# One-layer hybrid decoder on eight cores: new order of loads and first matmul tiles, early adds of squares, turned keys ahead of the query's sum

## The chip, the cores and the metric

The kernel runs on the eight cores of one Trainium2 chip, four to a die. There is no exchange between the cores: each computes 64 of the 512 output tokens and reads its own copy of the weights from memory. The time is the device time of the slowest core, in microseconds, as a median over runs. A profile is one further execution, recorded by the hardware on every core; its page shows the slowest core.

## What is computed

One layer over 16 meta tokens and 512 real ones, width 1024, in float32:

```python
hn = rms_norm(h, norm_mix_pre)
q_c, kv_c, k_pe, z, xbc, dt_raw = split_cols(hn @ w_in, IN_SPLITS)   # 384, 256, 64, 1024, 1536, 16 columns
attn = mla_group(q_c, kv_c, k_pe, ...)        # latent attention, 8 heads, rotary part of 64
ssm = ssd_group(z, xbc, dt_raw, ...)          # Mamba-2 mixer, 16 heads
mix = concatenate([rms_norm(attn), ssm]) @ w_out
h = h + rms_norm(mix, norm_mix_post)
h = h + rms_norm(conv_ffn(rms_norm(h), ...) , norm_ffn_post)         # 2816 wide, causal conv of width 3
```

`rms_norm` divides by the root of the mean square over the 1024 columns. The kernel multiplies x by w_in first and applies that factor to the product, so the sum of squares is wanted only after the first tiles.

## The kernel before

Every core lays x out transposed, 1024 columns as KD = 8 k tiles of 128 partitions, each 528 tokens wide (its own window of 66 at the end). The key, value and state channels need all 528 tokens; everything else only the window.

**Split tiles.** A product over all 528 tokens is made in a reduced float32 form, from two parts per operand. ScalarE's `upper(name)` (L547) rounds a weight block to its upper part, VectorE's `lower(name)` (L816) subtracts it from the block. For x, `x_parts(k)` on VectorE makes upper and lower part (L825, L829) for even k; for odd k ScalarE makes the upper part (`x_upper`, L558) and VectorE only the lower. `tile(name, ks)` on TensorE then issues, for each k and each half of 264 tokens, three matmuls (L1211 to L1213: upper by upper, upper by lower part of x, lower weight by upper x). With `follow=True` it waits for the lower part of that k tile of x. I call the six matmuls of one block and one k a piece; the opening has three blocks of eight pieces: `kd` (80 columns: rotary key and dt), `kv0` and `kv1` (128 latent columns each). Then come `B0`, `B1` and eight `xs` blocks.

**Order.** Each engine runs a program written out by hand in order, and waits on semaphores. SyncE issues all loads on one queue; `load(name)` takes the next weight block of a fixed stream (up to 4 KB by 128 partitions, 512 KB) into a ring of 17 places, waits until the block three ahead of it has landed, and where its place is taken until the matmuls of that block are done. Later loads wait in addition for points in TensorE's program, the last one at the end of the attention's values. x comes in five pieces (`X_CUTS`: k tile 0, 1, 2 and 3, 4 and 5, 6 and 7), `vec` holds all gains and biases. So in the opening the order of SyncE's program is the order of the queue.

**Squares.** ScalarE's `squares(k)` (L555) squares each k tile of x. VectorE adds the eight in three steps of 4, 2 and 1 tiles (L850, L852, L854; semaphore `s_sqadd`), and three matmuls with ones (L1244) spread the sum. ScalarE turns it into `rstd_b`, VectorE scales the tiles with it. `lower("B0")` stands behind the adds. The load into place 16 of the ring (block `uq4`) also waits for the adds, as it lies over the squares.

**Query's sum and turned keys.** After the query blocks and the blocks of the state's C part TensorE waits for `s_qsum` (VectorE's sum of squared query latents, L938), issues the sum over partitions (L1296), and then transposes the normed key latents, `kv_t` (made at L931), into eight 128 by 128 pieces (`turn`, L1200). Then it runs `tile("xs0", FRONT)`, two more transposes, four small matmuls (L1314 to L1317) and, behind a wait for `s_ktok` of 2 (both copies of the turned keys by ScalarE, L638 and L641), `query_chunk` (L1326). ScalarE's program from the query's sum on is: `rstd_q` (L550, L552), a table load (L612), three tanh, the two copies.

**Fillers.** `keep_busy(n, bank)` (L1228) issues n matmuls of ones with ones; the profile counts two for each. There are 20 ahead of the first piece, 4 behind it, and 8 ahead of the up projection, where TensorE needs the first two tiles of the new residual (`x2`, L1137, `s_x2`).

Of the kernel before, what the change touches and what calls it, by code (L numbers as in the profile page):

```python
# [9 lines left out]
ALU = mybir.AluOpType  # L10
# [11 lines left out]
WIN = OWN + HALO  # L22
# [123 lines left out]
def layer(nc, x_t, x_win, weights, vectors, skip, gains, cos, sin, rope_win, score_mask, y_t):  # L146
    with ExitStack() as ctx:
# [31 lines left out]
        ones = fixed("ones", [P, P])  # L179
# [215 lines left out]
        @block.sync  # L395
        def _(sp):
            def load(name):
                i = AT[name]
                h = home_at(i)
                if i >= QUEUED:  # L400
                    sp.wait_ge(*landed(STREAM[i - QUEUED][0]))
                if held(h, i):
                    sp.wait_ge(s_used, held(h, i)[-1] + 1)
                elif h == RING - 1:
                    sp.wait_ge(s_sqadd, 3)
                elif h == NORM_AT:
                    sp.wait_ge(s_kvt, KKV)
                    sp.wait_ge(s_mask, 1)
                elif h == QUERY_AT:
                    sp.wait_ge(*used("uq4"))  # L410
                elif h == LENT_AT:
                    sp.wait_ge(s_cb, 1)
                elif h == LENT_AT + 1:
                    sp.wait_ge(*used("uk1"))
                sp.dma_start(home[h][:, 0:STREAM[i][1]], weights[name]).then_inc(s_land[i % (QUEUED + 1)], 16)

            def load_x(c):
                a, b = X_CUTS[c]
                sp.dma_start(x32[:, a:b, :], x_t[:, a:b, :]).then_inc(s_x[c], 16)

            def load_table(out, table):
                sp.dma_start(out, table).then_inc(s_tab, 16)

            load("kd")
            load_x(0)
            sp.dma_start(vec[:, :], vectors).then_inc(s_vec, 16)
            load("kv0")
            load_x(1)
            load_x(2)
            load("kv1")  # L430
            load_x(3)
            load_x(4)
            load("B0")
            load_table(mask32[:, :], score_mask)
            load_table(rot_1[0:ROPE, :], cos)
            load_table(rot_1[ROPE:P, :], sin)
            load_table(rot_2[0:ROPE, :], sin)
            load_table(rot_2[ROPE:P, :], cos)
            load_table(skip_b[:, :], skip.broadcast_to([WIN, SH]))
            load_table(gain_rows[:, :], gains[0:1, :].rearrange("a (k p) -> (a k) p", p=P))  # L440
            for name, _, _ in STREAM[AT["B0"] + 1:LATE]:
                load(name)

            late = [name for name, _, _ in STREAM[LATE:]]
            sp.wait_ge(*used("xs5"))
            load(late[0])
            for name in late[1:15]:
                load(name)
            sp.wait_ge(s_st, XT)
            load(late[15])  # L450
            sp.wait_ge(s_y, 1)
            for name in late[16:20]:
                load(name)
            sp.wait_ge(s_S, RT)
            for name in late[20:26]:
                load(name)
            sp.wait_ge(s_ol, RT)
            for name in late[26:-12]:
                load(name)
            sp.wait_ge(s_x2, 4)  # L460
            for h in range(2):
                sp.dma_start(gain_l[h * OWN:(h + 1) * OWN, :],
                             gains[1:2, h * BANK:(h + 1) * BANK].broadcast_to([OWN, BANK])).then_inc(s_gain, 16)
            for name in late[-12:]:
                load(name)
            sp.wait_ge(s_yo, 1)
            sp.dma_start(y_t[:, 0:BANK], y_out[0:OWN, :]).then_inc(s_out, 16)
            sp.wait_ge(s_out, 32)
# [61 lines left out]
        def _(act):  # L530
# [10 lines left out]
            def upper(name):  # L541
                j = SPLIT_AT[name]
                w = STREAM[AT[name]][1]
                act.wait_ge(*landed(name))
                if j >= PARTS:
                    act.wait_ge(*used(SPLITS[j - PARTS]))
                sc.activation(whi[part_at(j)][:, 0:w], block_of(name), ACT.Copy).then_inc(s_hi, 1)  # L547
# [6 lines left out]
            def squares(k):  # L554
                sc.activation(sqk[:, k, :], x32[:, k, :], ACT.Square).then_inc(s_sq, 1)  # L555
# [4 lines left out]

            sc.preload_act_table_set("natural_log_exp_and_others")
            upper("kd")
            act.wait_ge(s_x[0], 16)
            squares(0)
            upper("kv0")
            act.wait_ge(s_vec, 16)
            act.wait_ge(s_x[1], 16)
            x_upper(1)
            squares(1)
            act.wait_ge(s_x[2], 16)  # L570
            x_upper(3)
            squares(2)
            squares(3)
            upper("kv1")
            act.wait_ge(s_x[3], 16)
            x_upper(5)
            squares(4)
# [224 lines left out]
        def _(dve):  # L802
# [10 lines left out]
            def lower(name):  # L813
                j = SPLIT_AT[name]
                dve.wait_ge(s_hi, j + 1)
                ve.tensor_tensor(lower_of(name), block_of(name), whi[part_at(j)][:, 0:STREAM[AT[name]][1]].bitcast(F32),  # L816
                                 ALU.subtract).then_inc(s_lo, 1)
# [4 lines left out]
            def x_parts(k):  # L822
                gain = vec[:, V_PRE + k:V_PRE + k + 1]
                if k % 2 == 0:
                    ve.tensor_scalar(xhi[:, k, :], x32[:, k, :], gain, None, ALU.mult).then_inc(s_xhi, 1)  # L825
                    dve.wait_ge(s_xhi, k // 2 + 1)
                else:
                    dve.wait_ge(s_xhia, k // 2 + 1)
                ve.scalar_tensor_tensor(xlo[:, k, :], x32[:, k, :], gain, xhi[:, k, :].bitcast(F32), ALU.mult,  # L829
                                        ALU.subtract).then_inc(s_xlo, 1)  # L830
# [5 lines left out]
            lower("kv0")  # L836
            dve.wait_ge(s_x[1], 16)
            x_parts(1)
            dve.wait_ge(s_x[2], 16)
            x_parts(2)  # L840
            x_parts(3)
            lower("kv1")
            dve.wait_ge(s_x[3], 16)
            x_parts(4)
            x_parts(5)
# [1 line left out]
            x_parts(6)  # L847
            x_parts(7)
            dve.wait_ge(s_sq, KD)
            ve.tensor_tensor(sqk[:, 0:4, :], sqk[:, 0:4, :], sqk[:, 4:8, :], ALU.add).then_inc(s_sqadd, 1)  # L850
            dve.wait_ge(s_sqadd, 1)
            ve.tensor_tensor(sqk[:, 0:2, :], sqk[:, 0:2, :], sqk[:, 2:4, :], ALU.add).then_inc(s_sqadd, 1)  # L852
            dve.wait_ge(s_sqadd, 2)
            ve.tensor_tensor(sqsum[:, :], sqk[:, 0, :], sqk[:, 1, :], ALU.add).then_inc(s_sqadd, 1)  # L854
            lower("B0")

            dve.wait_ge(s_rstd, 1)
            dve.wait_ge(s_sqadd, 3)
            dve.wait_ge(s_xw, 1)
            dve.wait_ge(*used("kd"))  # L860
            ve.tensor_tensor(two(kraw[:, :]), pair(0, ROPE), two(rstd_b[0:ROPE, :]), ALU.mult).then_inc(s_evac, 1)
# [329 lines left out]
        def _(pe):  # L1191
# [10 lines left out]
            def tile(name, ks, follow=False):  # L1202
                m = 80 if name == "kd" else P
                hi, lo = split_ready(name)
                for k in ks:
                    if follow:
                        pe.wait_ge(s_xlo, k + 1)
                    for h, (c0, c1) in enumerate(WHOLE):
                        out = ps[0:m, 2 * PAIR[name] + h, 0:HALF]
                        w = slice(k * m, (k + 1) * m)  # L1210
                        mm(out, hi[:, w], xhi[:, k, c0:c1], start=k == 0, stop=False)  # L1211
                        mm(out, hi[:, w], xlo[:, k, c0:c1], start=False, stop=False)  # L1212
                        ins = mm(out, lo[:, w], xhi[:, k, c0:c1], start=False, stop=k == KD - 1)  # L1213
                if KD - 1 in ks:
                    ins.then_inc(s_used, 1)
# [15 lines left out]
            tile("kd", (0,), follow=True)  # L1231
            keep_busy(4, 7)
            tile("kv0", (0,), follow=True)
            for ks in ((1,), (2,), (3,)):
                tile("kd", ks, follow=True)
                tile("kv0", ks)
            tile("kv1", FRONT)
            for ks in ((4, 5), (6, 7)):
                tile("kd", ks, follow=True)
                tile("kv0", ks)  # L1240
                tile("kv1", ks)
            pe.wait_ge(s_sqadd, 3)
            for i in range(3):
                ins = mm(ps[:, i, HALF:HALF + THIRD], ones[:, :], sqsum[:, i * THIRD:(i + 1) * THIRD], start=True, stop=True,  # L1244
                         skip_group_check=True)
# [41 lines left out]
            for i in range(2):  # L1287
# [4 lines left out]
                        ins = channels(5, 256 + g * CWIN, w[:, kk * GROUPS * STATE + g * P:kk * GROUPS * STATE + (g + 1) * P],  # L1292
                                       xwn[:, 4 * i + kk, :], i == 0 and kk == 0 and g == 0, i == 1 and kk == 3, CWIN)
                ins.then_inc(s_used, 1)
            pe.wait_ge(s_qsum, 1)
            mm(ps[:, 4, 256:256 + WIN], ones[:, :], qsum[:, :], start=True, stop=True, skip_group_check=True)\  # L1296
                .then_inc(s_qss, 1)
            pe.wait_ge(s_kvt, KKV)
            for t in range(PAST):
                for j in range(KKV):  # L1300
                    c = (t % 2) * R_KV + j * P
                    ins = turn(ps[:, 6 + t // 2, c:c + P], kv_t[:, j, t * P:(t + 1) * P], P)
            ins.then_inc(s_kvturn, 1)

            tile("xs0", FRONT)
            pe.wait_ge(s_cconv, 1)
# [281 lines left out]
                    ins = mm(ps[:, 5, WIN:2 * WIN], ones[:, :], mix_sq[:, m, :], start=m == 0, stop=m == KD - 1,  # L1588
                             skip_group_check=True)
            ins.then_inc(s_mixss, 1)  # L1590
            keep_busy(8, 4)

            def up(c, i):
                name = f"up{4 * c + i}"
# [151 lines left out]
```

## Time and profile before

| | us |
|---|---|
| median of 3 runs (275.49 to 277.23) | 275.79 |
| the profiled execution, its device time | 278.09 |
| its longest span, core 5 | 276.4 |
| its shortest span, core 1 | 271.6 |

The span goes from a core's first instruction to its last; the device time has 1.7 us more around it. In the profile PE is TensorE's matmuls, PEld its weight loads, DVE VectorE, ACT ScalarE, POOL GpSimd, SPq SyncE's queue. A line of a timeline gives start and length of a run of like instructions. In square brackets stand the engine's idle time ahead of it and what ended it. Matmuls overlap, so a matmul of 264 columns has a length of 0.28 us but follows the last after 0.12 us.

### The profile page before, as it was taken

The page shows a single profiled execution, that of the slowest core. Times are in us where ns is not written, and L with a number is a line of the kernel's source. Part 1 is how long each engine was busy: PE and PEld are TensorE (multiplying, and loading weights), DVE is VectorE, ACT ScalarE, POOL GpSimd, SP SyncE. Part 2 cuts the span into 40 slices and gives each one's busy share as a digit, 9 for nine tenths or more (in the row PEclk, how much of TensorE's full clock was granted, in tenths as well). Part 3 has the DMA queues.
Part 4 walks back from the last instruction along what each step waited for, and adds up shares of the span by engine and source line. Part 5 has one row for each costly group of instructions (what it writes and reads, how often), then busy time and mean ns, then how long its engine had stood idle before and what let it go on. Part 6 is the DMA issues. An engine that isn't in the chain of part 4 may idle for free.

```text
span 276.4 us, 9006 instructions; the slowest of 8 cores (271.6 to 276.4 us)
## 1 busy us (share of the span) xinstructions
PE 253.5 (92%) x4017; PEld 227.5 (82%) x4017; DVE 145.6 (53%) x300; ACT 90.8 (33%) x191; POOL 10.7 (4%) x33
## 2 busy tenths in 40 slices
PE   8699999899999799999999998996959899899992
PEld 8599988799989799999877777986949787787860
DVE  2497379982567965875472431020530555545442
ACT  3470451261634433222232334100103333342241
POOL 7122000000000000100000000000000000000000
PEclk9989999999999999999999999999997999999999
DMA  6998999897038987344799777698978898989401
GB/s 153 290 273 258 280 277 255 267 299 232 1 113 299 311 269 263 122 152 154 238 288 302 259 256 263 197 301 263 264 272 266 286 315 310 307 270 285 155 0 38
DMA packets 18704, 64.97 MB, mean 235 GB/s; under 512 B 2208, under 2 KB 2344, under 8 KB 18666
## 3 DMA queue, kind: packets, MB, share of 16 engines
q1 hardware_dynamic: 18586, 64.28, 73.3%
q8 instruction: 31, 0.51, 0.7%
q10 hardware_dynamic: 80, 0.13, 0.1%
q14 instruction: 7, 0.06, 0.1%
HBM read 64.14 MB, written 0.26 MB: 233 GB/s over the span
## 4 chain that ended last, share of the span: by engine, by line
PE 77%; DVE 8%; ACT 5%; issue 5%; DMA 3%; SPq 1%; ACTq 0%; DVEq 0%
PE ps L1219 27%; PE ps L1211 8%; PE ps L1212 7%; PE ps L1213 7%; PE ps L1609 7%; PE ps L1481 4%; PE ps L1452 3%; PE ps L1200 3%; DMA x<-x_t_d 3%; PE ps L1395 3%; DVE conv L896 3%; PE ps L1453 2%; PE ps L1326 1%; PE ps L1228 1%; DVE xpad L878 1%
## 5 line engine op out<-in xcount | busy, mean ns | idle before, releaser
L1211 PE MATMUL ps<-x_hi,weights_hi 128*128 128x264 f32 (+1 forms) x208 | 62.0, 298 | 2.6 <-DVE weights_lo L816 2.2
L1212 PE MATMUL ps<-x_lo,weights_hi 128*128 128x264 f32 (+1 forms) x208 | 59.6, 287 | 0.0
L1219 PEld LDWEIGHTS ps<-x,block 128*64 128x64 f32 x1408 | 47.7, 142 | 14.4 <-issue 13.6
L1213 PE MATMUL ps<-x_hi,weights_lo 128*128 128x264 f32 (+1 forms) x208 | 59.5, 286 | 0.0
L1219 PE MATMUL ps<-x,block 128*64 128x66 f32 x1408 | 48.2, 227 | 6.0 <-issue 5.9
L1211 PEld LDWEIGHTS ps<-x_hi,weights_hi 128*128 128x128 f32 (+1 forms) x208 | 39.1, 188 | 3.8 <-DVE weights_lo L816 2.4
L1212 PEld LDWEIGHTS ps<-x_lo,weights_hi 128*128 128x128 f32 (+1 forms) x208 | 39.1, 188 | 0.1
L1213 PEld LDWEIGHTS ps<-x_hi,weights_lo 128*128 128x128 f32 (+1 forms) x208 | 38.9, 187 | 0.0
L896 DVE SCALAR_TENSOR_TENSOR conv<-xpad,halved_taps,conv 128x528 f32<-128x528 f32 x30 | 23.0, 767 | 5.3 <-ACT conv L621 4.5
L816 DVE TENSOR_TENSOR weights_lo<-block,weights_hi 128x1024 fp32r<-128x1024 f32 (+1 forms) x13 | 16.0, 1229 | 14.9 <-ACT weights_hi L547 14.9
L1609 PE MATMUL ps<-block,act 128*64 128x512 f32 x88 | 22.9, 593 | 0.0
L1159 DVE SCALAR_TENSOR_TENSOR ffn_conv<-up,halved_gate_taps,ffn_conv 128x64 f32<-128x64 f32 x44 | 10.6, 282 | 17.9 <-ACT ffn_conv L779 17.5
L547 ACT ACTIVATE weights_hi<-block 128x1024 fp32r<-128x1024 f32 (+1 forms) x13 | 13.4, 1028 | 13.4 <-DMA block<-w_q_d 7.8
L1219 PE MATMUL ps<-x_window_normed,block 128*64 128x66 f32 (+1 forms) x416 | 14.4, 225 | 0.0
L1219 PEld LDWEIGHTS ps<-x_window_normed,block 128*64 128x64 f32 x416 | 13.0, 137 | 1.5 <-issue 0.7
L1228 PE MATMUL ps<-ones 128*128 128x128 f32 x82 | 12.5, 317 | 1.0 <-POOL stat L482 1.0
L779 ACT ACTIVATE ffn_conv<-up,halved_gate_taps 128x64 f32<-128x64 f32 x22 | 8.6, 436 | 14.2 <-DVE up L1149 14.2
L1481 PE MATMUL ps<-probs_t,kv_tok 128*64 128x106 f32 (+3 forms) x200 | 12.3, 262 | 0.8 <-ACT probs_t L715 0.8
L1228 PEld LDWEIGHTS ps<-ones 128*128 128x128 f32 x82 | 11.8, 230 | 1.1 <-POOL stat L482 1.0
L1481 PEld LDWEIGHTS ps<-probs_t,kv_tok 128*64 128x64 f32 (+1 forms) x200 | 9.4, 135 | 3.8 <-issue 0.9
L621 ACT ACTIVATE conv<-xpad,halved_taps 128x528 f32<-128x528 f32 x8 | 6.7, 832 | 17.3 <-DVE xpad L878 17.1
L878 DVE TENSOR_TENSOR xpad<-ps,rstd_b 128x528 f32<-128x528 f32 x10 | 7.0, 705 | 9.3 <-PE ps L1213 9.3
(232 smaller groups left out, 336.5 us busy)
## 6 DMA issues: line engine op xcount, KB each, us to landing
block<-w_up_d SPq DMA_DIRECT2D x44, 512.0 KB, 5.5
block<-w_dn_d SPq DMA_DIRECT2D x22, 512.0 KB, 5.5
block<-w_out_d SPq DMA_DIRECT2D x16, 512.0 KB, 5.0
block<-w_xs_d SPq DMA_DIRECT2D x8, 512.0 KB, 5.6
block<-w_z_d SPq DMA_DIRECT2D x8, 512.0 KB, 5.4
block<-w_uq_d SPq DMA_DIRECT2D x4, 512.0 KB, 5.9
x<-x_t_d SPq DMA_DIRECT2D x3, 528.0 KB, 12.0
block<-w_q_d SPq DMA_DIRECT2D x4, 384.0 KB, 7.5
```

Source lines behind the costliest of these rows:

```text
L547: sc.activation(whi[part_at(j)][:, 0:w], block_of(name), ACT.Copy).then_inc(s_hi, 1)
L816: ve.tensor_tensor(lower_of(name), block_of(name), whi[part_at(j)][:, 0:STREAM[AT[name]][1]].bitcast(F32), ALU.subtract).then_inc(s_lo, 1)
L878: ve.tensor_tensor(two(xpad[b][:, TAPS - 1:TAPS - 1 + TOK]), pair(PAIR[name]), two(rstd_b[:, :]), ALU.mult)\
L896: ins = ve.scalar_tensor_tensor(conv[b][:, :], xpad[b][:, t:t + TOK], tap(t), conv[b][:, :], ALU.mult, ALU.add)
L1159: ins = ve.scalar_tensor_tensor(cv[b % 2][:, i, :], u32[b % 2][:, i, t:t + OWN], w, cv[b % 2][:, i, :], ALU.mult, ALU.add)
L1211: mm(out, hi[:, w], xhi[:, k, c0:c1], start=k == 0, stop=False)
L1212: mm(out, hi[:, w], xlo[:, k, c0:c1], start=False, stop=False)
L1213: ins = mm(out, lo[:, w], xhi[:, k, c0:c1], start=False, stop=k == KD - 1)
L1219: ins = mm(ps[h * HP:(h + 1) * HP, bank, col0:col0 + n], w[:, h * HP:(h + 1) * HP], moving, start=first, stop=last, skip_group_check=True)
L1228: mm(ps[:, bank, 0:P], ones[:, :], ones[:, :], start=True, stop=True)
L1481: ins = mm(ps[h * HP:(h + 1) * HP, 5, ct * w:(ct + 1) * w], kv_tok[0:k, t, c:c + HP], probs_t[r % 2][0:k, t, 0:w], start=ct == 0 and t == ...
L1609: ins = mm(ps[h * OWN:(h + 1) * OWN, 6, :], act_t[:, j, :], w[:, h * BANK:(h + 1) * BANK], start=j == 0, stop=j == KF - 1)
```

## The change

The first latent block `kv0` and `vec` are loaded ahead of x's first k tile; the second, `kv1`, behind the first two pieces of x in place of the first three. ScalarE and VectorE cast `kv1` at the same place in their programs, ahead of x's third piece. TensorE runs two pieces of `kv1` behind the second k step, after three new fillers, and from k tile 2 on takes all three blocks at each step, where it took `kv1`'s first four pieces together. The adds of squares are four in place of three, over 2, 2, 2 and 1 tiles, the first of them behind x's third piece. The turned keys stand ahead of the query's sum. Two of eight fillers ahead of the up projection go.

```diff
@@ sync (SP) @@
                 elif h == RING - 1:
-                    sp.wait_ge(s_sqadd, 3)
+                    sp.wait_ge(s_sqadd, 4)
...
             load("kd")
-            load_x(0)
             sp.dma_start(vec[:, :], vectors).then_inc(s_vec, 16)
             load("kv0")
+            load_x(0)
             load_x(1)
+            load("kv1")
             load_x(2)
-            load("kv1")
             load_x(3)
             load_x(4)
             load("B0")
@@ scalar @@
             upper("kd")
+            upper("kv0")
             act.wait_ge(s_x[0], 16)
             squares(0)
-            upper("kv0")
             act.wait_ge(s_vec, 16)
             act.wait_ge(s_x[1], 16)
             x_upper(1)
             squares(1)
+            upper("kv1")
             act.wait_ge(s_x[2], 16)
             x_upper(3)
             squares(2)
             squares(3)
-            upper("kv1")
             act.wait_ge(s_x[3], 16)
@@ vector @@
             lower("kv0")
             dve.wait_ge(s_x[1], 16)
             x_parts(1)
+            lower("kv1")
             dve.wait_ge(s_x[2], 16)
             x_parts(2)
             x_parts(3)
-            lower("kv1")
+
+            def add_squares(n):
+                ve.tensor_tensor(sqk[:, 0:2, :], sqk[:, 0:2, :], sqk[:, 2 * n:2 * n + 2, :], ALU.add).then_inc(s_sqadd, 1)
+
+            dve.wait_ge(s_sq, 4)
+            add_squares(1)
             dve.wait_ge(s_x[3], 16)
...
             dve.wait_ge(s_sq, KD)
-            ve.tensor_tensor(sqk[:, 0:4, :], sqk[:, 0:4, :], sqk[:, 4:8, :], ALU.add).then_inc(s_sqadd, 1)
             dve.wait_ge(s_sqadd, 1)
-            ve.tensor_tensor(sqk[:, 0:2, :], sqk[:, 0:2, :], sqk[:, 2:4, :], ALU.add).then_inc(s_sqadd, 1)
+            add_squares(2)
             dve.wait_ge(s_sqadd, 2)
+            add_squares(3)
+            dve.wait_ge(s_sqadd, 3)
             ve.tensor_tensor(sqsum[:, :], sqk[:, 0, :], sqk[:, 1, :], ALU.add).then_inc(s_sqadd, 1)
             lower("B0")
 
             dve.wait_ge(s_rstd, 1)
-            dve.wait_ge(s_sqadd, 3)
+            dve.wait_ge(s_sqadd, 4)
@@ tensor @@
             tile("kd", (0,), follow=True)
             keep_busy(4, 7)
             tile("kv0", (0,), follow=True)
-            for ks in ((1,), (2,), (3,)):
-                tile("kd", ks, follow=True)
-                tile("kv0", ks)
-            tile("kv1", FRONT)
-            for ks in ((4, 5), (6, 7)):
+            tile("kd", (1,), follow=True)
+            tile("kv0", (1,))
+            keep_busy(3, 7)
+            tile("kv1", (0, 1))
+            for ks in ((2,), (3,), (4, 5), (6, 7)):
                 tile("kd", ks, follow=True)
                 tile("kv0", ks)
                 tile("kv1", ks)
-            pe.wait_ge(s_sqadd, 3)
+            pe.wait_ge(s_sqadd, 4)
...
-            pe.wait_ge(s_qsum, 1)
-            mm(ps[:, 4, 256:256 + WIN], ones[:, :], qsum[:, :], start=True, stop=True, skip_group_check=True)\
-                .then_inc(s_qss, 1)
             pe.wait_ge(s_kvt, KKV)
             for t in range(PAST):
                 for j in range(KKV):
                     c = (t % 2) * R_KV + j * P
                     ins = turn(ps[:, 6 + t // 2, c:c + P], kv_t[:, j, t * P:(t + 1) * P], P)
             ins.then_inc(s_kvturn, 1)
+            pe.wait_ge(s_qsum, 1)
+            mm(ps[:, 4, 256:256 + WIN], ones[:, :], qsum[:, :], start=True, stop=True, skip_group_check=True)\
+                .then_inc(s_qss, 1)
...
             ins.then_inc(s_mixss, 1)
-            keep_busy(8, 4)
+            keep_busy(6, 4)
```

TensorE's program at the opening (blocks _195 and _198 are `kd`, _196 and _199 `kv0`, _197 and _200 `kv1`), before, from the second step of `kv0` on:

```order
L1211 MATMUL ps<-x_hi,weights_hi_196 128x264
L1212 MATMUL ps<-x_lo,weights_hi_196 128x264
L1213 MATMUL ps<-x_hi,weights_lo_199 128x264
L1211 MATMUL ps<-x_hi,weights_hi_195 80x264
L1212 MATMUL ps<-x_lo,weights_hi_195 80x264
```

and after:

```order
L1218 MATMUL ps<-x_hi,weights_hi_196 128x264
L1219 MATMUL ps<-x_lo,weights_hi_196 128x264
L1220 MATMUL ps<-x_hi,weights_lo_199 128x264
L1235 MATMUL ps<-ones 128x128 x3
L1218 MATMUL ps<-x_hi,weights_hi_197 128x264
L1219 MATMUL ps<-x_lo,weights_hi_197 128x264
```

Where `kd`'s next piece followed, three fillers and the second latent block now stand.

SyncE's program in the opening, whose order is the queue's (`block_155` is `kv0`, `block_156` `kv1`, `x_92` is x):

```order
 L415 DMA block_154<-w_kd_d 128x640
-L419 DMA x_92<-x_t_d 128x528
-L426 DMA vec<-vectors_d 128x279
+L425 DMA vec<-vectors_d 128x279
 L415 DMA block_155<-w_kv_d 128x1024
-L419 DMA x_92<-x_t_d 128x528
-L419 DMA x_92<-x_t_d 128x1056
+L419 DMA x_92<-x_t_d 128x528 x2
 L415 DMA block_156<-w_kv_d 128x1024
-L419 DMA x_92<-x_t_d 128x1056 x2
+L419 DMA x_92<-x_t_d 128x1056 x3
 L415 DMA block_157<-w_B_d 128x1024
```

The first piece of x has moved behind `kv0`, its third behind `kv1`.

TensorE's program around the query's sum, before (`block_163` and `_164` are the C blocks):

```order
L1219 MATMUL ps<-x_window_normed,block_163 64x70 x16
L1219 MATMUL ps<-x_window_normed,block_164 64x70 x16
L1296 MATMUL ps<-q_square_sum,ones 128x66
L1200 MATMUL ps<-ident,kv_t 128x128 x8
L1211 MATMUL ps<-x_hi,weights_hi_197 128x264
```

and after:

```order
L1226 MATMUL ps<-x_window_normed,block_163 64x70 x16
L1226 MATMUL ps<-x_window_normed,block_164 64x70 x16
L1207 MATMUL ps<-ident,kv_t 128x128 x8
L1309 MATMUL ps<-q_square_sum,ones 128x66
L1218 MATMUL ps<-x_hi,weights_hi_197 128x264
```

The eight transposes have changed places with the one sum; the tile behind them is `xs0` in both.

## Rows read from the trace of the kernel before

**Rows 1.** The page, part 1: busy time of each engine, share, instructions.

```profile
PE 253.5 (92%) x4017; PEld 227.5 (82%) x4017; DVE 145.6 (53%) x300; ACT 90.8 (33%) x191; POOL 10.7 (4%) x33
```

**Rows 2.** Spans and clocks of the cores: span, mean granted clock.

```profile
core 4: 274.7 us, clock 0.988
core 5: 276.4 us, clock 0.986
```

**Rows 3.** Timeline, TensorE, core 5, opening: start, length, work [idle before <-releaser].

```profile
1.05 6.97 PE L1228 MATMUL ps<-ones 128*128 128x128 f32 x40 [1.05 <-POOL stat L482]
...
8.58 1.05 PE L1228 MATMUL ps<-ones 128*128 128x128 f32 x8
11.83 0.39 PE L1211 MATMUL ps<-x_hi,weights_hi 128*128 128x264 f32 x1 [2.19 <-DVE weights_lo L816]
...
13.33 0.48 PE L1211 MATMUL ps<-x_hi,weights_hi 128*80 128x264 f32 x1 [0.43 <-DVE x_lo L829]
...
16.02 0.28 PE L1211 MATMUL ps<-x_hi,weights_hi 128*80 128x264 f32 x1
```

**Rows 4.** The sum-of-squares matmuls in cores 5, 4, 0: lengths, first and last start.

```profile
L1244 PE MATMUL ps<-x_square_sum,ones x6: 312/312/313, 30.6 to 31.3; 128*128 128x176 f32 x6
...
L1244 PE MATMUL ps<-x_square_sum,ones x6: 312/312/313, 29.2 to 29.9; 128*128 128x176 f32 x6
...
L1244 PE MATMUL ps<-x_square_sum,ones x6: 312/312/313, 28.0 to 28.7; 128*128 128x176 f32 x6
```

**Rows 5.** Timeline, ScalarE and VectorE, core 5, opening.

```profile
9.46 1.06 ACT L547 ACTIVATE weights_hi<-block 128x1024 fp32r<-128x1024 f32 x1 [3.49 <-DMA block<-w_kv_d]
...
6.16 0.48 DVE L825 TENSOR_SCALAR x_hi<-x,vec 128x528 fp32r<-128x528 f32 x1
6.68 0.83 DVE L829 SCALAR_TENSOR_TENSOR x_lo<-x,vec,x_hi 128x528 fp32r<-128x528 f32 x1
10.55 1.23 DVE L816 TENSOR_TENSOR weights_lo<-block,weights_hi 128x1024 fp32r<-128x1024 f32 x1 [3.04 <-ACT weights_hi L547]
12.41 0.77 DVE L829 SCALAR_TENSOR_TENSOR x_lo<-x,vec,x_hi 128x528 fp32r<-128x528 f32 x1 [0.64 <-ACT x_hi L558]
```

**Rows 6.** Timeline, ScalarE, core 0 then core 4: the first latent block's cast.

```profile
8.50 1.06 ACT L547 ACTIVATE weights_hi<-block 128x1024 fp32r<-128x1024 f32 x1 [2.53 <-DMA block<-w_kv_d]
...
8.59 1.06 ACT L547 ACTIVATE weights_hi<-block 128x1024 fp32r<-128x1024 f32 x1 [2.86 <-DMA block<-w_kv_d]
```

**Rows 7.** Timeline, TensorE, core 3 then core 0: idle ahead of that block.

```profile
11.61 0.39 PE L1211 MATMUL ps<-x_hi,weights_hi 128*128 128x264 f32 x1 [1.82 <-DVE weights_lo L816]
...
10.87 0.39 PE L1211 MATMUL ps<-x_hi,weights_hi 128*128 128x264 f32 x1 [1.40 <-DVE weights_lo L816]
```

**Rows 8.** Windows, core 5: PE, PEld, DVE, ACT, POOL busy, granted clock, DMA share, GB/s.

```profile
14.00:16.00 2.00, 2.00 (x11) 2.00 (x10) 1.55 (x3) 1.49 (x3) 0.00 (x0) 0.50 0.90 304
```

**Rows 9.** Timeline, core 5, TensorE, then ScalarE, then VectorE, around the turned keys.

```profile
54.02 0.44 PE L1296 MATMUL ps<-q_square_sum,ones 128*128 128x66 f32 x2 [1.05 <-DVE q_square_sum L938]
54.29 1.04 PE L1200 MATMUL ps<-ident,kv_t 128*128 128x128 f32 x8
...
59.08 3.02 PE L1326 MATMUL ps<-q_normed,block 128*64 128x66 f32 x96
...
55.12 1.28 ACT L612 ACT_TABLE_LOAD   x1
...
58.61 0.36 ACT L641 ACTIVATE kv_tok<-ps 16x256 f32<-16x256 f32 x1
...
48.50 1.44 DVE L931 SCALAR_TENSOR_TENSOR kv_t<-kv_raw,vec,rstd_kv 128x528 f32<-128x528 f32 x2
```

**Rows 10.** Timeline, core 5, TensorE, then VectorE, ahead of the up projection.

```profile
197.23 2.00 PE L1228 MATMUL ps<-ones 128*128 128x128 f32 x16
...
206.32 4.97 PE L1219 MATMUL ps<-x,block 128*64 128x66 f32 x106 [3.44 <-issue]
...
198.40 0.29 DVE L1137 TENSOR_TENSOR x<-mix_gain_ffn,x_window_ffn 128x132 f32<-128x132 f32 x1
```


## Prediction

> **What bounds the kernel now.** I read the page's busy table first: TensorE is busy for 92% of the span [rows 1], so only what shortens its program or its waits can pay. The view of the cores then gives the spans; core 5 is the slowest with 276.4 us, 1.7 us more than core 4, at nearly the same clock [rows 2]. The timeline of the opening on core 5 shows its idle stretches. The first fillers run until 8.02 us (1.05 + 6.97), `kd`'s first piece and four fillers until 9.63 (8.58 + 1.05), then TensorE idles for 2.19 us for the lower part of `kv0`, and 0.43 us for the lower part of x's second k tile; from 13.33 us it never waits again until the sum of squares, at 30.6 us [rows 3, 4]. So after 13.33 us the opening is TensorE's own work, and the other engines have slack there.
>
> The price of a piece: from 16.02 us, where the third piece of `kd` begins, to 30.6 us are 20 pieces, 14.6 us, so 0.73 us each [rows 3, 4]. The two pieces from 13.33 to 16.02 us took 2.69 us, where 1.46 would do. In that stretch the granted clock was 0.50, the lower of its two levels, 1.2 GHz [rows 8]. So the idle of 2.19 and 0.43 us cost core 5 another 1.2 us behind it. Core 3 had an idle of 1.82 us in this place, core 0 one of 1.40 us [rows 7]; core 0 reaches its sum at 28.0 us, core 4 at 29.2, core 5 at 30.6 [rows 4].
>
> **The opening.** `kv0` now has `kd` and `vec` ahead of it, but x's first k tile has `kd`, `vec` and `kv0` ahead. With itself these are the four transfers that had to be in before `kv0` could be cast until now. So I let x's first tile land where `kv0` did, at about 9.46 us in core 5, 8.59 in core 4, 8.50 in core 0 (starts of its cast) [rows 5, 6]. VectorE then makes upper and lower part, 0.52 to the next start and 0.83 us: `kd`'s first piece begins at 10.85 us where it began at about 7.8. `lower("kv0")` still stands behind these two on VectorE and takes 1.23 us [rows 5], so `kv0` is ready at 12.0 us although it landed earlier. The piece of `kd` (0.73) and four fillers (1.0, from eight in 1.05 us [rows 3]) cover that: `kv0` begins at 12.55 us. Two pieces of k tile 1 and this one make 2.2 us; x's second tile is ready at 12.41 + 0.77 = 13.2 us as before [rows 5], just in time. At 14.75 us three fillers follow, 0.75 us. `kv1` needs its cast at 1.06 and subtraction at 1.23 us after x's second tile is through: its landing I put at 12.1 us or a little later (776 KB behind `kv0`'s old place, at the 304 GB/s of the row [rows 8]); ScalarE is busy with x's second tile until 12.6 us, so `kv1` is ready at 14.9 us, and the fillers hide it. From 15.5 us 20 pieces remain: 14.6 us, end at 30.1 us.
>
> At the same clock the old order would have ended at 13.33 + 22 × 0.73 = 29.4 us. So the order itself costs 0.7 us in core 5: 0.75 us are the new fillers. The same sum for core 0 is 8.50 + 20.6 = 29.1 against 28.0. For core 4 it is 29.2 by itself and up to 29.9 if its second k tile comes as late as it did, against 29.2.
>
> Three terms cost nothing. The first add of squares (two tiles, between 0.7 and 1.3 us) stands ahead of x's fourth piece on VectorE, whose lower part TensorE wants some 4 us later, at the fifth k step. The rest of the adds ends near 25.3 us with 5 us to spare; without that cover each microsecond would go onto the sum of squares. `uq4`'s load is far behind the adds in SyncE's queue.
>
> **The clock in the opening.** TensorE is idle now from 8.02 to 10.85 us in core 5, 2.8 us in one stretch, and in the others about as long (core 0 gets about 9.85 - 7.1). The trace has no such stretch so early: its longest of 2.19 and 1.82 us came before a fall of the clock, 1.40 us did not [rows 3, 7]. I take a fall for likely in most cores. Its price by rows is 1.2 us [rows 3, 8]; as all that stands behind it is work without a wait, I take 1.4, between 1.2 and 1.7 (an estimate: half as much again as the two slow pieces lost, if a third piece falls in the slow stretch). The Trainium skill ("TensorE: Matmul & The Clock Gate", What's actually happening) says that the array is throttled by default and activity releases it; the fall in core 5 agrees, and by that rule a longer idle makes a fall likelier. By the rule the sum is the forecast's, without a fall it is that of rival D.
>
> With a fall, core 5 ends its opening at 31.5 us (+0.9 us, since it had a fall before), core 4 at 30.6 to 31.3 (+1.4 to 2.1), core 0 at 30.5 (+2.5). Core 5 ended 1.7 us behind core 4, so with these both come to nearly the same end: the slowest core ends 0.9 us later than in the profiled run. The runs' median is 2.3 us below the profiled one (275.79 against 278.09), so in a typical run no slow core paid as much; such a run pays up to 2.1 us. I take +1.3 for the median.
>
> **The turned keys.** `kv_t` is ready at 49.94 us (48.50 + 1.44), TensorE is idle from 52.97 to 54.02 us for the query's sum, and the eight transposes take about 1.0 us [rows 9]. So they fit into this idle stretch, the sum is issued where it was, and `xs0` begins 1.0 us earlier. That gain ends at `query_chunk`: it waits for ScalarE's second copy of the keys, which ends at 58.61 + 0.36 = 58.97 us, and the matmuls began at 59.08 [rows 9]. ScalarE comes to this copy by the square root after the query's sum, a table load of 1.28 us and the tanh, one after another, and the start of that chain does not move. Gain 0.1 us, bounds 0 and 1.05 (if ScalarE's copy came earlier). What is late next is that copy, not TensorE.
>
> **Two fillers fewer.** Sixteen matmuls take 2.00 us, twelve 1.5 us; `x2`'s first two tiles are ready at 198.40 + 0.29 = 198.69, the fillers now end at 198.7 [rows 10]. The up projection begins 0.5 us earlier and then waits for a weight block that lands at 206.3 us after 3.44 us of idle [rows 10]; landing does not hang on these fillers. Gain 0, bound 0.5 us.
>
> **Sum.** +1.3 - 0.1 - 0 = +1.2 us. Loads of later stages wait for points in TensorE's program, so a later front shifts them too and I carry it to the end. 275.79 + 1.2 gives 277.0 us.
>
> **Rivals.**
> A. x's first tile comes early. If it lands at 8.5 us in core 5, one microsecond earlier, the opening ends at 29.1 us and the idle stretch is 1.9 us, with fewer falls. Then the slowest core is 0.3 to 1.5 us ahead of before, 275.0 us. For it: x's tile has half the bytes of `kv0`, and might pass while that block's last packets are under way. Against it: the same bytes have to move.
> The Trainium skill ("DMA: Bandwidth & Descriptors", Two DMAs through the same engine are not ordered) says descriptors of a queue start in order but are pipelined. The landings of the rows, `kv0` at 9.46 us and x's later pieces behind it, agree with the order; no run here shows how early a small piece can get through.
> B. The other side: the turned keys' microsecond survives. If copy and tanh start earlier with the turned keys, 1.0 us are won, and with 0.5 us of fillers and no falls in the opening (-1.2 in core 5, +0.7 order) the sum is -2.0, 273.8 us. It decides where ScalarE's copy ends below 58.0 us. Against it: ScalarE's row of work from the table load on.
> C. Falls in every core, and x's first tile a microsecond later, as `kv0` and it share the queue: +1.0 +2.1 +0.5 = +3.6, 279.4 us.
> D. No falls at all: +0.7 - 0.1 in most cores, and -0.6 in core 5, about 275.9 us: no change.
>
> **How the numbers follow.** Forecast with falls, 0.50 (276.2 to 278.3 on its own); D 0.18; A 0.14; B 0.06; C 0.12. The range from 274.8 to 279.0 leaves out B and most of C. One per cent is 2.76 us, about what a measurement of this kernel can tell from no change. Faster by over 1% needs more than B gives: 0.05. Slower by over 1% is C and the top of the forecast: 0.15. Same: 0.80.
>
> **What would show it.** Right: `kd`'s first matmul at 10 to 11 us; the sum of squares at 30 to 31.5 us in most cores, and a granted clock of 0.5 somewhere between 10 and 16 us in most of them; no wait of TensorE for the query's sum, but one of about 1.0 us ahead of `query_chunk` for ScalarE's key copy; the up projection 0.5 us closer to the fillers and a longer wait for landing behind it. Wrong: `kd`'s first matmul before 9.5 us, a wait for `kv1` or x behind 15 us, a copy of the keys that ends earlier against the query's sum, or full clocks in the opening of most cores.

## The result and the profile after

| | before | changed |
|---|---|---|
| median, us | 276.21 (6 runs) | 278.73 (6 runs) |
| ratio, 95% interval | | 1.0094 (1.0054 to 1.0134) |
| device time of the profiled execution | 278.09 | 278.77 |
| its longest and shortest span | 276.4, 271.6 | 277.0, 272.8 |

The change costs 2.5 us. The forecast was 277.0 with a range to 279.0, so the sign and the range hold, and the size is twice what the sum gave: +2.5 against +1.2 us. In some executions the cores of one die have a lower granted clock and the time is some per cent longer; the ratios and mean spans in this document leave these executions out.

The page, busy times, answers to [rows 1]:

```profile
PE 253.0 (91%) x4019; PEld 227.0 (82%) x4019; DVE 145.6 (53%) x301; ACT 90.7 (33%) x191; POOL 10.9 (4%) x33
```

The view of the cores of the changed kernel, answers to [rows 2]:

```profile
core 1: 277.0 us, clock 0.982
...
core 5: 272.8 us, clock 0.985
core 6: 276.5 us, clock 1.000
```

TensorE's work is the same; the slowest core is another one. Its timeline in the opening, TensorE, core 1, answers to [rows 3]:

```profile
1.05 6.36 PE L1235 MATMUL ps<-ones 128*128 128x128 f32 x40 [1.05 <-POOL stat L482]
12.03 0.48 PE L1218 MATMUL ps<-x_hi,weights_hi 128*80 128x264 f32 x1 [4.63 <-DVE x_lo L829]
...
13.40 1.91 PE L1235 MATMUL ps<-ones 128*128 128x128 f32 x8
```

VectorE in core 1, then in core 6, where x's first tile is taken up as it lands, answers to [rows 5, 6]:

```profile
10.59 0.49 DVE L825 TENSOR_SCALAR x_hi<-x,vec 128x528 fp32r<-128x528 f32 x1 [4.35 <-DMA x<-x_t_d]
...
9.23 0.49 DVE L825 TENSOR_SCALAR x_hi<-x,vec 128x528 fp32r<-128x528 f32 x1 [3.56 <-DMA x<-x_t_d]
```

The windows of core 1 (columns as in [rows 8]), and the sum-of-squares matmuls in core 1, then core 6, answers to [rows 4]:

```profile
12.00:14.00 2.00, 1.97 (x9) 2.00 (x10) 1.93 (x3) 1.70 (x3) 0.00 (x0) 0.50 1.03 351
14.00:16.00 2.00, 2.00 (x12) 2.00 (x11) 1.97 (x3) 1.56 (x3) 0.00 (x0) 0.50 1.03 288
16.00:18.00 2.00, 2.00 (x11) 2.00 (x11) 2.00 (x4) 1.88 (x4) 0.00 (x0) 0.50 0.99 259
```

```profile
L1251 PE MATMUL ps<-x_square_sum,ones x6: 312/312/313, 33.9 to 34.6; 128*128 128x176 f32 x6
...
L1251 PE MATMUL ps<-x_square_sum,ones x6: 312/312/313, 29.7 to 30.5; 128*128 128x176 f32 x6
```

Core 1 idles for 4.63 us until x's first tile is split, and then works for more than 6 us at the lower clock, 1.2 GHz (granted clock 0.50 in three windows running); eight fillers take 1.91 us where they took 1.05. It reaches its sum of squares at 33.9 us. Core 6 had its tile 1.4 us earlier, idled for less, kept the full clock and was there at 29.7 us. Over the eight cores the sum of squares begins at 31.4 us in the mean, where it was 29.1. Four cores had a fall of the clock in the opening (1, 3, 4, 5), two had before (3, 5).

Around the turned keys, core 1, TensorE, then ScalarE, answers to [rows 9]:

```profile
56.18 1.09 PE L1207 MATMUL ps<-ident,kv_t 128*128 128x128 f32 x8
57.30 0.44 PE L1309 MATMUL ps<-q_square_sum,ones 128*128 128x66 f32 x2
...
62.30 1.91 PE L1333 MATMUL ps<-q_normed,block 128*64 128x66 f32 x58 [0.60 <-ACT kv_tok L641]
...
58.41 1.28 ACT L612 ACT_TABLE_LOAD   x1
...
61.89 0.36 ACT L641 ACTIVATE kv_tok<-ps 16x256 f32<-16x256 f32 x1
```

The wait for the query's sum is gone, and a wait of 0.60 us for ScalarE's key copy stands ahead of `query_chunk`. From the sum over the query to `query_chunk` are 5.00 us (57.30 to 62.30) where 5.06 were (54.02 to 59.08) [rows 9].

Ahead of the up projection, core 1, TensorE, then VectorE, answers to [rows 10]:

```profile
199.05 1.55 PE L1235 MATMUL ps<-ones 128*128 128x128 f32 x12
200.66 3.61 PE L1226 MATMUL ps<-x,block 128*64 128x66 f32 x116
205.92 3.38 PE L1226 MATMUL ps<-x,block 128*64 128x66 f32 x108 [1.65 <-issue]
...
200.22 0.29 DVE L1144 TENSOR_TENSOR x<-mix_gain_ffn,x_window_ffn 128x132 f32<-128x132 f32 x1
```

The up projection begins 1.6 us behind the fillers' start (1.9 before), and stands still for the landing of a block 5 us later. The forecast expected that wait to grow; in the mean over the cores it is 1.7 us in both profiles.

### The profile page after: what moved, and what is told of

Same layout as the page of the kernel before. It is cut to its first block, busy times and chain, and to the rows that moved or that the text cites. A ratio compares the mean times of both kernels' runs of the same rounds, so it can differ in the third digit from the quotient of the medians.

```text
span 277.0 us, 9012 instructions; the slowest of 8 cores (272.8 to 277.0 us)
## 1 busy us (share of the span) xinstructions
PE 253.0 (91%) x4019; PEld 227.0 (82%) x4019; DVE 145.6 (53%) x301; ACT 90.7 (33%) x191; POOL 10.9 (4%) x33
## 4 chain that ended last, share of the span: by engine, by line
PE 80%; ACT 6%; DVE 5%; issue 4%; DMA 3%; SPq 0%; ACTq 0%
PE ps L1226 28%; PE ps L1218 8%; PE ps L1219 8%; PE ps L1220 8%; PE ps L1616 7%; PE ps L1488 4%; PE ps L1207 3%; PE ps L1459 3%; DMA x<-x_t_d 3%; PE ps L1402 3%; PE ps L1235 2%; PE ps L1460 2%; PE ps L1333 1%; DVE conv L903 1%; PE ps L1376 1%
## 5 line engine op out<-in xcount | busy, mean ns | idle before, releaser
L1226 PEld LDWEIGHTS ps<-x,block 128*64 128x64 f32 x1408 | 46.1, 138 | 15.2 <-issue 14.5
L1226 PE MATMUL ps<-x,block 128*64 128x66 f32 x1408 | 46.5, 222 | 7.0 <-issue 7.0
L1166 DVE SCALAR_TENSOR_TENSOR ffn_conv<-up,halved_gate_taps,ffn_conv 128x64 f32<-128x64 f32 x44 | 10.6, 281 | 17.7 <-ACT ffn_conv L779 17.3
L1235 PE MATMUL ps<-ones 128*128 128x128 f32 x84 | 13.1, 320 | 1.0 <-POOL stat L482 1.0
```

Of the source, the lines that this page charges most:

```text
L1166: ins = ve.scalar_tensor_tensor(cv[b % 2][:, i, :], u32[b % 2][:, i, t:t + OWN], w, cv[b % 2][:, i, :], ALU.mult, ALU.add)
L1226: ins = mm(ps[h * HP:(h + 1) * HP, bank, col0:col0 + n], w[:, h * HP:(h + 1) * HP], moving, start=first, stop=last, skip_group_check=True)
L1235: mm(ps[:, bank, 0:P], ones[:, :], ones[:, :], start=True, stop=True)
```

## The experiments

All kernels of a batch ran in turn on one chip with the kernel before, 5 rounds. Beside the ratio of the times I read the mean of the eight core spans over the compared runs, which scatters less than the slowest core, and from the one profile of each the start of the first sum-of-squares matmul as a mean over the cores, and the number of cores with a granted clock near 0.5 between 10 and 18 us ("falls").

| kernel | ratio to before (95%) | mean core span against before, us | sum of squares, us | falls |
|---|---|---|---|---|
| before, as first profiled | | | 29.1 | 2 |
| changed, as first profiled | 1.0094 (1.0054 to 1.0134) | | 31.4 | 4 |
| opening_only | 1.0105 (1.0069 to 1.0141) | 275.6 / 273.6 | 30.8 | 3 |
| keys_and_fillers | 1.0010 (0.9967 to 1.0052) | 273.6 / 273.6 | 29.1 | 2 |
| x0_first | 1.0046 (0.9998 to 1.0094) | 274.7 / 273.6 | 29.6 | 1 |
| more_fillers (30) | 1.0125 (1.0044 to 1.0207) | | 31.0 | 1 |
| keys_early | 1.0008 (0.9958 to 1.0058) | 273.2 / 273.6 | 29.0 | 2 |
| bridge | 0.9994 (0.9943 to 1.0044) | 273.4 / 273.6 | 28.8 | 0 |
| keys_early_bridge | 0.9971 (0.9920 to 1.0022) | 272.3 / 273.6 | 28.8 | 0 |
| x0_first_no_fillers | too few runs to compare | | 30.0 | 2 |
| x0_late | 1.0071 (1.0034 to 1.0108) | 276.2 / 274.8 | 31.4 | 7 |
| changed_again | 1.0108 (1.0055 to 1.0162) | 276.9 / 274.8 | 31.6 | 5 |
| more_fillers_32 | 1.0017 (0.9976 to 1.0057) | 275.1 / 274.8 | 30.9 | 0 |
| keys_early_bridge_2 | 0.9968 (0.9935 to 1.0000) | 274.3 / 274.8 | 28.9 | 0 |

**Which part costs.** First the opening alone, then the other two edits alone. `opening_only` is the changed kernel with

```diff
+            pe.wait_ge(s_qsum, 1)
+            mm(ps[:, 4, 256:256 + WIN], ones[:, :], qsum[:, :], start=True, stop=True, skip_group_check=True)\
+                .then_inc(s_qss, 1)
             pe.wait_ge(s_kvt, KKV)
...
             ins.then_inc(s_kvturn, 1)
-            pe.wait_ge(s_qsum, 1)
-            mm(ps[:, 4, 256:256 + WIN], ones[:, :], qsum[:, :], start=True, stop=True, skip_group_check=True)\
-                .then_inc(s_qss, 1)
...
-            keep_busy(6, 4)
+            keep_busy(8, 4)
```

> The opening of the changed kernel (loads, casts, tile order, three new fillers, four adds of squares), with the query's sum ahead of the turned keys and eight fillers ahead of the up projection, as before. Theory (the opening carries the whole loss, the other two edits are worth about nothing): 2.0 to 2.8 us slower than before, within 0.3 us of the changed kernel; no wait for the key copy at query_chunk, the old wait of 1.05 us for the query's sum instead. Rival (the turned keys or the fillers brought something, and the opening cost more): slower than the changed kernel by 0.6 to 1.5 us.

`keys_and_fillers` is the kernel before with exactly these two edits the other way round.

> The old opening, with only the turned keys ahead of the query's sum and two fillers fewer ahead of the up projection. Theory (ScalarE's key copy takes the gain back): between 0.3 us faster and 0.1 us slower than before, with a wait of 0.6 us for the key copy ahead of query_chunk. Rival (the gain survives): 1.0 to 1.5 us faster.

The opening alone costs 1.05%, 1.9 us in the mean core span; the other two together change nothing that can be told (1.0010, and the same mean span). In all eight cores of `keys_and_fillers` `query_chunk` begins 28.4 us after the sum of squares, in the kernel before 28.4 to 28.5. So the loss is the opening's. By its ratio `opening_only` is 2.9 us slower, just above the 2.8 expected; its other signs, the wait of 1.05 us for the query's sum and none for the key copy, came as expected, and so did the wait of 0.60 us for the copy in `keys_and_fillers`.

**Which part of the opening.** `x0_first` is the changed kernel with x's first tile loaded early again:

```diff
             load("kd")
+            load_x(0)
             sp.dma_start(vec[:, :], vectors).then_inc(s_vec, 16)
             load("kv0")
-            load_x(0)
             load_x(1)
```

> The changed kernel with x's first k tile loaded behind kd again, ahead of vec and kv0; kv1 stays behind x's second piece, and all programs of the compute engines stay as changed. Theory (the late first piece of x is what costs, by a later start and by falls of the clock; the new fillers cost the rest): kd's first matmul back near 7.8 us, the sum of squares at 28.8 to 29.8 us in cores at full clock, 0.3 to 1.0 us slower than before, 1.5 to 2.2 us faster than the changed kernel. Rival (the order of the tiles, three blocks a step, is what costs): no more than 0.5 us faster than the changed kernel.

`x0_late` is the reverse: the kernel before with only that load (and ScalarE's square of it) behind `vec` and `kv0`:

```diff
             load("kd")
-            load_x(0)
             sp.dma_start(vec[:, :], vectors).then_inc(s_vec, 16)
             load("kv0")
+            load_x(0)
             load_x(1)
...
             upper("kd")
+            upper("kv0")
             act.wait_ge(s_x[0], 16)
             squares(0)
-            upper("kv0")
```

> The kernel before with one thing changed: x's first k tile is loaded (and squared) behind vec and kv0 in place of ahead of them; no other tile order, no new fillers, kv1 where it was. Theory (the late first piece costs by itself, through a late start and more falls of the clock): kd's first matmul at 10.6 to 12 us, sum of squares at 29.3 to 30.2 us in cores at full clock and 1.2 us or more later with a fall, falls in three cores or more, mean of the eight core spans 0.9 to 1.9 us above before. Rival (it costs only together with the new order): within 0.4 us of before.

The two agree from both sides that the late load costs, and that it is not all. With the early load, the rest of the new opening brings the sum of squares to 29.6 us, 0.5 later than before, and costs 1.1 us of mean span, 1.3 us by the ratio where at most 1.0 was expected; why the span loses more than the opening is open. The late load by itself brings it to 31.4 us with falls in seven cores, and costs 1.4 us of mean span, inside what was expected. Core 5 of `x0_late`, VectorE and then the window of 12 to 14 us:

```profile
9.98 0.49 DVE L825 TENSOR_SCALAR x_hi<-x,vec 128x528 fp32r<-128x528 f32 x1 [4.31 <-DMA x<-x_t_d]
```

```profile
12.00:14.00 2.00, 2.00 (x12) 2.00 (x11) 1.92 (x4) 2.00 (x5) 0.00 (x0) 0.54 1.02 333
```

x's first tile is taken up at 9.98 us, and TensorE works behind it at a granted clock of 0.54.

**The three new fillers.** `x0_first_no_fillers` is `x0_first` without `keep_busy(3, 7)`.

> The changed kernel with x's first k tile behind kd again, and without the three new fillers ahead of kv1. Theory (of the opening's loss 0.6 us are the fillers, the rest is the late first piece): sum of squares at 28.3 to 29.5 us in cores at full clock, 0.4 to 0.8 us earlier than with the fillers, and the kernel within 0.4 us of before. Rival (without fillers TensorE waits for kv1 instead, so nothing is won): sum of squares within 0.2 us of that with the fillers, 0.5 to 1.3 us slower than before.

Only two of its times can be compared, which is too few. The profile decides for the rival: in cores at full clock the sum of squares begins at 29.6 us (six cores), with the fillers at 29.4 (seven cores). TensorE, core 2:

```profile
11.99 0.32 PE L1218 MATMUL ps<-x_hi,weights_hi 128*80 128x264 f32 x1 [0.48 <-DVE x_lo L829]
14.59 0.39 PE L1218 MATMUL ps<-x_hi,weights_hi 128*128 128x264 f32 x1 [0.95 <-DVE weights_lo L816]
```

Without fillers TensorE waits 0.95 us for the lower part of `kv1`. With x's first tile early the fillers stand in a wait; there it is the early wish for `kv1` that costs.

In the changed kernel itself TensorE comes to this place later, and the same does not hold. Core 2 of its profile, a core at full clock, VectorE, then TensorE:

```profile
13.95 1.23 DVE L816 TENSOR_TENSOR weights_lo<-block,weights_hi 128x1024 fp32r<-128x1024 f32 x1 [0.81 <-ACT weights_hi L547]
...
15.30 0.83 PE L1235 MATMUL ps<-ones 128*128 128x128 f32 x6
15.88 0.37 PE L1218 MATMUL ps<-x_hi,weights_hi 128*128 128x264 f32 x1
```

`kv1`'s lower part is ready at 15.18 us, the fillers begin at 15.30 and the block at 15.88. So it was in 16 of the 24 cores of the three profiles with this opening; in the others part of the fillers covered a wait. As an estimate from these rows, the three fillers cost 0.47 us in the mean over the 24 cores. The changed kernel without them was not run.

**The clock.** `more_fillers` is the changed kernel with

```diff
-            keep_busy(20, 7)
+            keep_busy(30, 7)
```

> The changed kernel with 30 fillers in place of 20 ahead of the first piece, so that TensorE is busy for 2.5 us more of its idle stretch. Theory (the idle stretch lowers the clock, and this costs about 1.1 us as a mean over cores, more in the slowest): no fall of the clock in the opening, or in one core at most, and 0.8 to 2.0 us faster than the changed kernel. Rival (only the late data cost, and the slow clock lies beside waits): within 0.4 us of the changed kernel.

Its times say little: only three can be compared, and the ratio's interval is wide. In the opening the falls went down to one. The question went to a second kernel with 32, next to the changed kernel in the same rounds.

> The changed kernel once more, on the chip and in the rounds of its relatives. Theory: 1.8 to 2.8 us slower than before, mean of the core spans 1.5 to 2.3 us above before, falls of the clock in the opening in three to five cores, within 0.4 us of the kernel with the opening alone.

> The changed kernel with 32 fillers in place of 20 ahead of the first piece, 3 us more work in the idle stretch. Theory: falls in the opening in one core at most, mean of the core spans 0.6 to 1.4 us below the changed kernel of the same rounds. Rival (fillers push the start back as much as the clock gives): within 0.3 us of it.

The changed kernel came out 3.0 us slower than before by its ratio, a little above the range; mean span (2.1 us) and falls (five) lie in theirs. TensorE in core 5 of `more_fillers_32`, and its window:

```profile
1.05 9.25 PE L1235 MATMUL ps<-ones 128*128 128x128 f32 x64 [1.05 <-POOL stat L482]
11.84 0.32 PE L1218 MATMUL ps<-x_hi,weights_hi 128*80 128x264 f32 x1 [1.54 <-DVE x_lo L829]
```

```profile
12.00:14.00 2.00, 2.00 (x19) 2.00 (x19) 1.55 (x2) 1.27 (x2) 0.00 (x0) 1.00 0.97 309
```

The first piece begins as late as in the changed kernel (11.84 us), but the idle stretch is 1.54 us in place of 4.06 in that core, and no core falls. The time goes from 1.0108 to 1.0017 of before, by work that computes nothing. That is more than the opening shows: the sum of squares is 0.8 us earlier as a mean (30.9 against 31.6), the mean span 1.9 us less, where at most 1.4 was expected. Where the rest comes from, one profile each can't tell; it stays open.

**Is there more in the old opening?** `bridge` is the kernel before with 11 fillers in place of 4 behind `kd`'s first piece.

```diff
             tile("kd", (0,), follow=True)
-            keep_busy(4, 7)
+            keep_busy(11, 7)
```

> The kernel before, with 11 fillers in place of 4 between the first piece of kd and the first of kv0, 1.75 us more work in an idle stretch of 1.4 to 2.2 us. Theory (the idle stretch lowers the clock in a quarter of the cores, at 1.2 us each): no fall of the clock in the opening, sum of squares at 28.0 to 29.7 us in all cores, 0.2 to 0.8 us faster. Rival (falls come from elsewhere, fillers only delay): 0 to 0.5 us slower, falls in about two cores as before.

No core falls, and the sum of squares lies at 28.4 to 29.4 us in all of them. The gain in time is too small to be told from none (0.9994).

**The key copy.** `keys_early` turns the keys behind the last query block, ahead of the C blocks, and moves ScalarE's large copy:

```diff
             sc.activation(qsq[:, :, :], ...).then_inc(s_qsq, 1)
+            act.wait_ge(s_kvturn, 1)
+            sc.activation(kv_tok[:, 0:PAST, :], ...).then_inc(s_ktok, 1)
...
             sc.activation(c_t[:, :, :], conv_c[:, :, :], ACT.Tanh).then_inc(s_ctanh, 1)
-            act.wait_ge(s_kvturn, 1)
-            sc.activation(kv_tok[:, 0:PAST, :], ...).then_inc(s_ktok, 1)
```

> The kernel before, with the eight turned keys issued behind the last query block, ahead of the C blocks, and ScalarE's large copy of them moved into its idle time ahead of the square root of the query's sum. Theory (what holds query_chunk is ScalarE's chain of square root, table load, tanh and two copies, of which the large copy of 1.01 us is one link): query_chunk begins 27.4 to 27.7 us after the sum of squares, where it began 28.5 us after it, and the kernel is 0.6 to 1.1 us faster than before. Rival (another wait takes its place, or the gain is lost at the block landings further back): below 0.3 us.

Core 1, TensorE, then ScalarE:

```profile
57.80 3.02 PE L1326 MATMUL ps<-q_normed,block 128*64 128x66 f32 x96
...
51.53 1.02 ACT L611 ACTIVATE kv_tok<-ps 128x1024 f32<-128x1024 f32 x1 [0.68 <-PE ps L1200]
...
57.22 0.36 ACT L641 ACTIVATE kv_tok<-ps 16x256 f32<-16x256 f32 x1
```

The large copy now lies in ScalarE's idle time, and `query_chunk` begins 27.7 to 27.8 us after the sum of squares in every core, 0.75 us sooner. So ScalarE's chain was what held it. In the time the 0.6 to 1.1 us expected can't be seen (1.0008, interval half a per cent to each side).

> Both of the above together in the kernel before. If the two gains add: 0.9 to 1.7 us faster than before and 3 to 4 us faster than the changed kernel. If the block landings of the second half take them back: within 0.5 us of before.

> The kernel before with the turned keys and their large copy early, and 9 fillers in place of 4 behind kd's first piece. Theory: query_chunk 27.7 us after the sum of squares, a fall of the clock in one core at most, mean of the core spans 0.7 to 1.3 us below before, the time 0.3 to 1.2 us below. Rival (landings of blocks in the second half take it): within 0.3 us.

Both together are 0.3% faster than before twice over (0.9971 and, with 9 fillers, 0.9968, interval 0.9935 to 1.0000), and 1.3 and 0.5 us less in the mean span; the gains did not quite add up to the 0.9 us that the first expectation asked for, and the second mean span falls short of its 0.7. Against the changed kernel of the same rounds the second is 1.4% faster. Against the kernel before it is at the edge of what these runs can tell.

## Why the prediction was right in sign and short in size

**x's first tile** was the step that failed. "So I let x's first tile land where `kv0` did" put it at 9.46 us in core 5, 8.59 in core 4, 8.50 in core 0. It was taken up at 10.39, 9.25 and 9.79 us, and at 9.2 to 10.6 us over the cores, 9.9 in the mean, where `kv0` had been taken up at 8.9 in the mean. The same four transfers were in the queue, and the issue was no later (SyncE issued `kv0` at 2.18 us before and x's first two pieces from 2.16 us after, core 1); the last of the four landed 1 us later when it was the small one. Why is open. That microsecond stood in rival C, as a thing added to the worst case, and belonged in the sum. The result lies between the forecast (+1.2) and that rival (+3.6).

**The new order** was to cost 0.7 us at full clock. In cores without a fall the sum of squares begins at 28.7 us with the old opening (18 cores of three profiles), at 29.4 with the new order and the early load (7 cores). The size is right. The forecast put it down to "the new fillers", and for the changed kernel that is mostly so: from `kd`'s first matmul to the sum of squares are 19.0 us in cores without a fall or a wait, 18.4 us in the one core of `x0_late` that kept its clock, and three fillers take 0.6 us. With the early load it is `kv1` that comes late, with or without fillers. With the late load the sum begins at 30.5 us (12 cores of three profiles), another 1.1 us for the late tile.

**The falls.** "I take a fall for likely in most cores": 12 of 24 cores of the three profiles with the new opening had one, 6 of 24 with the old opening. Their price was right: 32.1 against 30.5 us, 1.6 us, where 1.2 to 1.7 was given; from `kd`'s first matmul on it is the same 1.6 (20.6 against 19.0 us), so it is not the later tile of those cores. One core stayed at the lower clock for more than 6 us and took 21.9 us there, 2.8 us more; the prediction had no such case, and this was the slowest core. Together, 1.8 us of later start at full clock, half of the cores at 1.6 less a quarter at 1.5, is 2.2 us, which is what the means show (31.3 against 29.1). That the result stayed in the range is in part luck: the late tile was priced too low, the falls were expected in too many cores.

The tile and the falls are not two separate costs. In the 24 cores with the new opening, those that fell had idled 3.0 to 4.6 us ahead of `kd`'s first matmul, those that did not 2.3 to 3.5 us. And the prediction's reading that an idle of 1.40 us brings no fall did not hold elsewhere: one core each of `keys_and_fillers` and `keys_early` fell behind idle stretches of 1.4 and 0.5 us.

In `more_fillers_32`, `bridge` and the two kernels built on it, where fillers stand in the idle stretch, none of 32 cores fell; in `more_fillers`, with two fillers fewer, one of eight did. The Trainium skill ("TensorE: Matmul & The Clock Gate", What's actually happening) calls the lower clock the default that activity releases; these runs agree with it.

**The turned keys** brought what was forecast: the new wait is the key copy's, and 0.06 us are left. The wait was 0.60 us, not 1.0; the gain was right, the wait's size was not. `keys_early` shows the mechanism: with the copy out of the chain, the same transposes are worth 0.75 us.

**The two fillers** brought 0.3 us at their place, where 0.5 was expected, and nothing that can be told in the time, as said.

**Carried to the end.** From the sum of squares to the attention's last stage (`probs_t`, at 171.28 us in core 1) are 137.4 us, as in core 5 before (168.07 less 30.6 is 137.5). So the shift is whole there. Behind it stand waits for block landings. Core 5 of the changed kernel lost only 4.4 us to them and ended first, with a sum of squares at 32.5 us, core 1 8.2 us. TensorE's waits, core 5, then core 1:

```profile
PE ps L1226 <- issue: 4.4, 4, 1.9
...
PE ps L1226 <- issue: 8.2, 9, 1.6
```

Over 74 core records the span grows by 0.97 us (standard error 0.15) for each microsecond by which that stage starts later, with a scatter of 1.7 us. These are the profiles of the kernel before, of the changed kernel and of the first eight experiments, without six cores whose granted clock was 0.81 from 220 to 260 us. "I carry it to the end" was right. That the scatter comes from the landings is argued from the two cores above, not shown. It is why 0.75 us ahead of it doesn't show in the slowest core's time.

**Early adds of squares** cost nothing: the last one ends at 26.3 to 28.1 us over the cores, 3 us or more ahead of the matmul that reads its result.

## What to carry to other kernels

Don't put the first operand that lets the matrix engine start behind a larger one, even if both are wanted soon: here the engine started 3 us later, a longer idle stretch stood ahead of it, and more cores went on at the lower clock. Where such a stretch can't be removed, work without result in it may pay (1.0108 to 1.0017 here; in the old opening, with its shorter stretches, 0.9994, which is nothing that can be told). And when a wait is filled by moved work, look for the next wait behind it on the other engine's chain: here the microsecond came back only when ScalarE's copy was moved too.

## What was not expected of the hardware

- The same bytes in another order landed 1 us later when a piece of 264 KB was last behind 512 KB (9.9 us in the mean) than with the 512 KB last (8.9 us).
- Idle stretches of TensorE of 1.4 to 2.2 us early in the kernel were followed by a fall of the clock in some cores and not in others; 2.3 to 4.6 us in half of them. Two cores kept the lower clock until about 18 us although they worked without a pause from 12 us on: one had idled 4.63 us (core 1 of the changed kernel), the other 5.08 us (core 0 of `x0_late`).
